# First gate tile in the attention tail, on-chip hand-over after the output projection, and one program for gate and last projection

## The diff under test

The first gate tile z is projected by PE inside `att`, in the five slots after the last unit's projection, 15 matmuls a slot, into PSUM that `comb` shares; the weights of gate tiles 0 and 1 are split in `att`. `comb` then begins with the gate of tile 0 and the product of tile 1, and turns three of the 16 state-space tiles after each gate tile from tile 1 on. At its end it loads the first two rows of the output weights for `mix`. `mix` keeps the transposed, normalised tiles on chip as high and low halves, which `front` uses where they lie; `front` reads and splits no hidden tiles any more. `glu` and `final` become one program, `close`: PE works on two output tiles for every arriving input tile, weight tiles are loaded two ahead, and the first two row tiles of the last projection take their last part straight from the gate in SBUF. The diff, cut to its core:

```diff
@@ -475,7 +472,8 @@
                 if n >= 2:
                     sp.wait_ge(w_hi, n - 1)
                     sp.wait_ge(w_lo, n - 1)
-                sp.dma_start(raw[:, n % 2], w_att[n // 3, n % 3]).then_inc(raw_in[n % 2], 16)
+                src = w_att[n // 3, n % 3] if n < 3 * UNITS else w_z[n - 3 * UNITS]
+                sp.dma_start(raw[:, n % 2], src).then_inc(raw_in[n % 2], 16)
...
@@ -522,11 +520,11 @@
 
             def store(unit):
                 g, pair = divmod(unit, PAIRS)
-                sp.wait_ge(o_out, SLOTS * (unit + 1))
-                sp.dma_start(o_scratch[g][pair], o_sb[:, unit % 2]).then_inc(o_stored, 16)
                 if pair == PAIRS - 1:
                     sp.wait_ge(expd, 4 * SLOTS * (unit + 1))
                     by_class(st[:, g % 2].rearrange("p i h s -> p i (h s)"), st_scratch[g], g, st_stored[g])
+                sp.wait_ge(o_out, SLOTS * (unit + 1))
+                sp.dma_start(o_scratch[g][pair], o_sb[:, unit % 2]).then_inc(o_stored, 16)
 
...
             for proj in range(UNITS):
-                if proj + 1 < UNITS:
-                    raw_load(3 * (proj + 1) + K_TILE)
-                    raw_load(3 * (proj + 1) + Q_TILE)
+                raw_load(3 * (proj + 1) + K_TILE)
+                raw_load(3 * (proj + 1) + Q_TILE)
...
-            for proj, s, (scoring, turning, summing) in slots():
+            z_share = -(-3 * CHUNK_MMS // SLOTS)
+            for at, (proj, s, (scoring, turning, summing)) in enumerate(slots()):
                 if summing is not None:
                     values(summing)
                 if scoring is not None:
@@ -899,9 +894,11 @@
                     value_turn(scoring // SLOTS)
                 if proj is not None:
                     project(proj, PER_SLOT * s, PER_SLOT * (s + 1))
-
-
-def combine_stage(nc, w_z, ident_d, select_d, hT, o_scratch, st_scratch, y_scratch, placed_f, f_scratch):
+                elif at < (UNITS + 1) * SLOTS:
+                    project(UNITS, z_share * s, min(z_share * (s + 1), 3 * CHUNK_MMS))
...
+
+        def turns_after(n, c):
+
+            q = NCH * (n - 1) + c
+            return q if q < FT else None
+
...
+            w_load(2)
+            w_load(3)
             sp.wait_ge(sel_out, 1)
             o_load(0)
-            o_load(1)
-            for n in range(KT):
...
+                for c in range(NCH):
+                    q = turns_after(n, c)
+                    if q is not None:
+                        f_store(q)
+                        if q + 2 < FT:
+                            f_load(q + 2)
+                if n == 1:
+                    o_load(1)
+                y_store(n - 1)
+                if n + 1 < KT:
+                    o_load(n + 1)
+            for k in range(EARLY_W):
+                sp.dma_start(early[:, k], next_w[:, k]).then_inc(early_in, 16)
             y_store(KT - 1)
+            sp.wait_ge(early_in, 16 * EARLY_W)
             sp.wait_ge(f_stored, 16 * FT)
             for c in range(NCH):
...
+            def gates(n, c):
+                lo, cnt = CHUNKS[c]
+                if n >= 1:
+                    act.wait_ge(z_done, NCH * (n - 1) + c + 1)
                 if n >= 2:
-                    act.wait_ge(z_done, NCH * (n - 1))
-                act.copy(wh[:, n % 2], raw[:, n % 2]).then_inc(w_hi, 1)
+                    act.wait_ge(y_done, NCH * (n - 2) + c + 1)
+                act.activation(gate[:, n % 2, lo:lo + cnt], zb[:, c, 0:cnt], ACT.Silu).then_inc(gated, 1)
...
-            w_split(0)
+            for c in range(NCH):
+                gates(0, c)
+            act.wait_ge(shares, 3 + GROUPS)
+            act.activation(part[:], share[:], ACT.Exp).then_inc(exps, 1)
             act.wait_ge(sel_in, 16)
             act.copy(select[:], select_raw).then_inc(sel_out, 1)
-            act.wait_ge(shares, 3 + GROUPS)
-            act.activation(part[:], share[:], ACT.Exp).then_inc(exps, 1)
-            w_split(1)
...
+            for n in range(1, KT):
+                for c in range(NCH):
+                    gates(n, c)
+                    if turns_after(n, c) is not None:
+                        f_evac(turns_after(n, c))
+                if n + 2 < KT:
+                    w_split(n + 2)
+                if n == 1:
...
-            for n in range(KT):
-                pe.wait_ge(w_lo, n + 1)
+            for n in range(1, KT):
+                if n >= 2:
+                    pe.wait_ge(w_lo, n - 1)
                 for c, (lo, cnt) in enumerate(CHUNKS):
-                    if n >= 1:
-                        pe.wait_ge(gated, NCH * (n - 1) + c + 1)
+                    pe.wait_ge(gated, NCH * (n - 1) + c + 1)
                     cols = slice(lo, lo + cnt)
                     for k in range(KT):
...
-                        f_turn(2 * n + c)
-                if n == 0:
+                    if turns_after(n, c) is not None:
+                        f_turn(turns_after(n, c))
+                if n == 1:
                     pe.wait_ge(shares, SHARES)
                     for c, (lo, cnt) in enumerate(CHUNKS):
                         for i in range(lo // P, (lo + cnt) // P):
                             last = pe.transpose(bc[0:GH, c, i * P - lo:(i + 1) * P - lo],
                                                 share[:, i].rearrange("p g h -> p (g h)"), ident[:])
                         last.then_inc(c_turned, 1)
+                    pe.wait_ge(sel_out, 1)
+                    for c in range(NCH):
+                        spread_shares(0, c)
             for c in range(NCH):
                 spread_shares(KT - 1, c)
...
+EARLY_W = 2
+EARLY_AT = 221152
+
+
+def mix_stage(nc, src, w_d, early, res, gain, res_out, hh, hl, ident_d):
...
+        more = m.sb("raw", [P, EARLY_W, D])
...
-            def tile_load(i):
+            def y_load(i):
                 if i >= 2:
                     sp.wait_ge(y_lo, i - 1)
-                    sp.wait_ge(added, i - 1)
                 sp.dma_start(yt[:, i % 2], src[i]).then_inc(y_in[i % 2], 16)
...
-            if split_w is None:
-                for k in range(KT):
-                    sp.dma_start(raw[:, k], w_d[:, k]).then_inc(raw_in[k], 16)
-            tile_load(1)
+
+            def x_load(i):
+                sp.dma_start(xr[:], res[i * P:(i + 1) * P, :]).then_inc(x_in, 16)
+
+            def w_load(k):
+                if k >= SLOTS_W:
+                    j = k - SLOTS_W
+                    sp.wait_ge(w_lo[j % 2], j // 2 + 1)
+                sp.dma_start(raw(k), w_d[:, k]).then_inc(raw_in[k], 16)
+
+            y_load(0)
...
+            def h_rest(i):
+                for h in range(2):
+                    dve.wait_ge(h_hi, 2 * i + h + 1)
+                    dve.tensor_tensor(turned_tile(hl, i, h), tb[:, i % 2, h].rearrange("p (k t) -> p k t", k=4),
+                                      f(turned_tile(hh, i, h)), ALU.subtract).then_inc(h_lo, 1)
...
-            for i in range(TILES):
-                sp.dma_start(hraw[:, i], h_scratch[i]).then_inc(h_in[i], 16)
...
-            for i in range(TILES):
-                act.wait_ge(h_in[i], 16)
-                act.copy(hh[:, :, i * P:(i + 1) * P], hraw[:, i]).then_inc(h_hi, 1)
             for n in range(NT):
...
@@ -1700,8 +1708,6 @@
             for n in range(NT):
                 pe.wait_ge(w_lo, n + 1)
...
+            def store(n):
+                sp.wait_ge(mul, MULS * (n + 1))
+                sp.dma_start(mid[:, :, n].rearrange("i p t -> p i t"), sg[:].rearrange("p (i t) -> p i t", t=P))\
+                  .then_inc(stored, 16)
...
+            for b in range(2, NB):
+                v_load(b)
+            z_load(0)
+            z_load(1)
             for n in range(KT):
-                if n + 1 < KT:
-                    sp.wait_ge(w_lo, n + 1)
-                    sp.dma_start(raw[:], w_d[n + 1]).then_inc(raw_in, 16)
                 if n >= 1:
                     sp.wait_ge(next_lo, n)
-                sp.dma_start(nraw[:], next_w[:, n]).then_inc(next_in, 16)
-                sp.wait_ge(mul, 3 * (n + 1))
-                sp.dma_start(dest[:, :, n].rearrange("i p t -> p i t"), sg[:].rearrange("p (i t) -> p i t", t=P))\
-                  .then_inc(stored, 16)
-                if n + 1 < KT:
-                    sp.dma_start(z[:], z_scratch[n + 1]).then_inc(z_in, 16)
+                sp.dma_start(nraw[:], w2_d[:, n]).then_inc(next_in, 16)
+                if n + 2 < KT:
+                    w_load(n + 2)
+                if n < KT - 1:
+                    store(n)
+                if n + 2 < KT:
+                    z_load(n + 2)
+            sp.wait_ge(stored, 16 * (KT - 1))
+            sp.dma_start(yt[0][:, 0:KT - 1], mid[0, :, 0:KT - 1]).then_inc(y_in[0], 16)
+            sp.wait_ge(done, ALL)
+            sp.dma_start(yt[1][:, 0:KT - 1], mid[1, :, 0:KT - 1]).then_inc(y_in[1], 16)
+            x_load(0)
+            sp.dma_start(g[:], gain).then_inc(gain_in, 16)
+            store(KT - 1)
+            x_load(1)
...
```

(236 more changed lines are left out.)

294 lines of the change are left out of this document (150 added, 144 removed).

## The computation

```python
h = rmsnorm(x, attn_norm)
proj = h @ attn_w_in                      # q, k, v of three groups, then z
for g, (window, dilation) in enumerate(GROUP_PATTERNS):
    outs[g], lses[g] = dilated_window_attention(rope(q), rope(k), v)
o = sum(softmax(lses)[g] * outs[g])
x = x + (o * silu(z)) @ attn_w_out        # the output projection
h = rmsnorm(x, ssm_norm)
u, z = split(h @ ssm_w_in)
y = s5_forward(u) + s5_backward(u) + d * u
g = gelu(y)
y = g * sigmoid(g @ w_glu + b_glu) * silu(z)
y = rmsnorm(x + y @ ssm_w_out, final_norm)
```

## The kernel as it stood

| what | value |
|---|---|
| median of 3 runs (lowest, highest) | 2436.84 us (2435.55, 2439.59) |
| the profiled execution, its span | 2437.28 us, 2435.4 us |
| PE busy, share of the span | 2219.4 us, 91% |
| PEld, DVE, ACT, POOL busy | 1850.8, 1108.6, 796.8, 886.6 us |
| granted PE clock, mean of the span | 0.951 |
| granted PE clock, 60 to 1310 us (attention) | 1.00 |
| granted PE clock, 1370 to 1540, 1540 to 1620 us | 0.91, 0.85 |
| granted PE clock, 2300 to 2436 us | 0.92 |

### One profiled run, no edit

How to read it: one execution, slowest core, us unless ns; L and a number is a source line. 1 busy time by engine, 2 the same in 40 slices (tenths; PEclk the granted TensorE clock), 3 DMA queues, 4 the chain that set the end, 5 groups by cost and what they waited for, 6 DMA issues and landing times. The chain is left out here.

```text
span 2435.4 us, 36279 instructions
## 1 busy us (share of the span) xinstructions
PE 2219.4 (91%) x13738; PEld 1850.8 (76%) x13738; DVE 1108.6 (46%) x2358; ACT 796.8 (33%) x2038; POOL 886.6 (36%) x1326
## 2 busy tenths in 40 slices
PE   4999999999999999999999959979699996859798
PEld 3788888888888888888888848858588775747687
DVE  6233343344434444433343424453345799844433
ACT  4233333333333333333333332232333311242221
POOL 0776666666666666651121103220011111501200
PEclk6999999999999999999999989989899998879899
DMA  4122322222223222222322157855455454944433
GB/s 160 48 59 83 92 91 87 81 81 84 89 85 95 92 83 81 81 90 59 88 60 79 33 185 259 280 201 173 186 163 171 150 179 140 275 155 156 138 128 121
DMA packets 150314, 300.77 MB, mean 123 GB/s; under 512 B 33408, under 2 KB 89472, under 8 KB 146816
## 3 DMA queue, kind: packets, MB, share of 16 engines
q1 hardware_dynamic: 150144, 298.48, 38.6%
HBM read 179.18 MB, written 87.79 MB: 110 GB/s over the span
## 5 line engine op out<-in xcount | busy, mean ns | idle before, releaser
L886 PE MATMUL att_pj<-hT_hi,att_wh 128*128 128x512 f32 (+1 forms) x1728 | 616.8, 357 | 9.7 <-DVE att_wl L732 7.7
L886 PE MATMUL att_pj<-hT_hi,att_wl 128*128 128x512 f32 (+1 forms) x1728 | 616.4, 357 | 0.0
L886 PE MATMUL att_pj<-hT_lo,att_wh 128*128 128x512 f32 (+1 forms) x1728 | 615.3, 356 | 0.0
L630 POOL TENSOR_TENSOR att_sw<-att_sw,att_rope 128x1280 f32<-128x1280 f32 x48 | 200.0, 4167 | 544.3 <-DMA att_sw<-att_t 544.1
L886 PEld LDWEIGHTS att_pj<-hT_hi,att_wh 128*128 128x128 f32 x1728 | 327.4, 189 | 59.7 <-DVE att_wl L732 9.7
L886 PEld LDWEIGHTS att_pj<-hT_lo,att_wh 128*128 128x128 f32 x1728 | 327.3, 189 | 45.1
L886 PEld LDWEIGHTS att_pj<-hT_hi,att_wl 128*128 128x128 f32 x1728 | 327.1, 189 | 43.5
L654 ACT ACTIVATE att_pr<-att_pr,att_stats 128x128 f32<-128x128 f32 (+2 forms) x480 | 213.1, 448 | 271.6 <-DVE att_stats L746 271.6
L692 ACT COPY att_t<-att_pj 128x512 f32<-128x512 f32 (+1 forms) x216 | 107.8, 507 | 319.4 <-PE att_pj L886 319.4
L609 POOL TENSOR_TENSOR att_prod<-att_power,att_ab 128x128 f32<-128x128 f32 x416 | 161.4, 419 | 8.4
L732 DVE TENSOR_TENSOR att_wl<-att_raw,att_wh 128x1024 fp32r<-128x1024 f32 x72 | 92.4, 1283 | 148.5 <-ACT att_wh L643 148.5
(11 more groups left out here) (252 smaller groups left out, 4052.8 us busy)
## 6 DMA issues: line engine op xcount, KB each, us to landing
att_raw<-in_w_att_dram SPq DMA_DIRECT2D x72, 512.0 KB, 3.5
att_sw<-att_t SPq DMA_DIRECT2D x192, 160.0 KB, 3.8
o_scratch<-att_o SPq DMA_DIRECT2D x24, 640.0 KB, 5.6
comb_o<-o_scratch SPq DMA_DIRECT2D x24, 640.0 KB, 6.4
placed_f<-att_place SPq DMA_DIRECT2D x8, 1024.0 KB, 4.4
e_scratch<-att_place SPq DMA_DIRECT2D x8, 1024.0 KB, 4.5
comb_fpre<-placed_f SPq DMA_DIRECT2D x16, 512.0 KB, 5.9
f_scratch<-comb_ft SPq DMA_DIRECT2D x16, 512.0 KB, 3.6
```

The lines of the kernel that those rows point to most:

```text
L630: pool.tensor_tensor(sw[:], sw[:], rope[:, 1], ALU.mult).then_inc(sin_done, 1)
L886: last = pe.matmul(pj[:, c % 3, 0:n], w[:, which, kt], h[:, kt, lo:lo + n], start=(r == 0), stop=(r == CHUNK_MMS - 1))
```

## Timing with the edit

Faster: a run takes 1.4% less time than it did.

The changed kernel takes 2402.26 us (median of 4, 2396.98 to 2404.32) against 2436.2 us before: a ratio of 0.9858, 95% interval 0.9842 to 0.9874, or 34 us less. The profiled execution took 2396.98 us, the quickest of the four, with a span of 2394.9 us.

What follows compares the result with a forecast made beforehand. PE was taken to bound the kernel, busy for 91% of the span and losing time at seams. Savings of 9 + 2 + 6 + 11 + 2 + 15 = 45 us, plus 2 of clock, made 2390 us, range 2372 to 2411.

Steps and rivals of the forecast that it cites:

- The seam before the last projection: Between gate and last projection: 15.8 us nearly vanish, as PE goes on with the first row tile already split; 15 less.
- The gate itself: Gate in the merged last program: 11 us less from a second product at the start, 2 less from waits.
- a second output tile in the gaps between arriving input tiles: Start of the gate: tile 1's 14 us shrink to 1.8, later splits cost 1 back; 11 us less.
- the late weights: Gate: the third tile's weights come late, set against low-half waits that mostly go; 2 us less together.
- waits for low halves: Gate: PE's waits such as 1.96 us mostly go; with the third tile's late weights, 2 us less.
- Moving a gate tile into the attention tail: Attention and combination: 7 us more in the tail, 14 and 7 less in combination and seam, 5 more for shares; net 9 less.
- the shares of the three groups: Combination, between tiles 1 and 2: uncovered wait of 4.8 us plus three exposed rounds, about 5 us more.
- The seam before the output projection: Before the output projection: early weights shorten 14.9 us by about 2.
- The on-chip hand-over: Front: no reading and splitting of hidden tiles, first weights still loaded and split; 15.5 us become about 9.5, 6 less.
- The extra clock: Whole kernel: fewer pauses should give 2 us of granted clock.
- The way to end slower: Attention tail hides nothing (7 us more), gate-store waits reach PE in six tiles, about 8 us each: 2445 us; slower 0.04.

## Afterwards

### Why the prediction came out as it did

The forecast was 2390 us, 46 less; measured were 34 less, inside its range of 2372 to 2411, and the chances leaned the right way. The merged last program gave what was forecast, in part by another route, and moving a gate tile cost where a gain was forecast.

**The main cause of the gain is the merged last program.** With gate and last projection put back as two programs the kernel took 2434.3 us against 2402.3: 32 of the 34 us. The seam before the last projection (PE's idle stretch between the two programs), forecast to shrink by 15, went from 15.76 to 0.19 us of idle PE, since its first row tile is split while the gate still runs. The gate itself, forecast 13 us shorter, went from 141.8 to 129.7 us.

**But the gate's 12 us did not come by the step that was named; that the size fits is luck.** The forecast said that a second output tile in the gaps between arriving input tiles saves most of a tile's 14 us. With one tile at the start, as before, the changed kernel took 2402.7 us and its gate 129.3 us: that step is worth nothing. In the traces the second tile saves PE 13.8 us later on; it gives back 3.8 us in a longer start, 7.9 in a wait for the third tile's weights and 2.6 in a lower granted clock after that wait (0.52 in the ten us around its end). The forecast had named the late weights, but counted on 2 us less in all; 8.5 us of waits for low halves went, and 7.9 came. Taking their wait away changed nothing either (2403.4 us), as PE then waited 4.7 us for the first sigmoid and 3.1 at the end: ACT, before it does the first sigmoid or splits those weights, casts a row of the last projection's weights, whose load was queued behind two others. What did shorten the gate is the weight tiles loaded two ahead: PE's waits for low halves went (8.5 us before, 2.48 and 1.96 among them). With the two programs put back, the seven tiles after the first took 112.9 us, 7.9 of them such waits, at a granted clock of 0.94; with one program, and one tile at its start, they took 96.6 us without a wait, at 1.00 (the first tile, which waits for its inputs, took 2.7 us more). This is read from traces; no kernel changed the weight loads alone.

**The step that failed in the sum is the combination.** Moving a gate tile into the attention tail was forecast at 9 us less: 7 more in the tail (about 6.3 in the two traces, PE's last attention matmul ending at 1424.6 instead of 1418.3; with attention put back as before it ended at 1421.8 in another execution, so this size is rough), 7 less at the seam (16.82 to 9.95), 14 less in the combination and 5 more for the shares of the three groups, which nothing covers any more. The combination should have come to 156 - 14 + 5 = 147 us; it took 158.8. The sum left out that the change also bunches the state-space turns (loading, transposing and storing of small tiles), three after a gate tile instead of two. The second turn's copy by ACT waits for the store of the first, the third turn's load is issued right behind that store, and both stand behind some 3 MB of other traffic; at one such place ACT stood 6.14 us and PE 3.22 us. PE waited 7.6 us for turns in all, and the granted clock of the combination was 0.90 instead of 0.95: 0.66 in the ten us from 1530, after the wait of 3.22, where it was 1.00 with two turns a tile and no wait. With two turns a tile and nothing else changed, the combination took 147.2 us and the kernel 2387.5 us. With attention and combination put back as before it took 2393.7 us. So this part of the change, as built, made the kernel 8.5 us slower, where 9 less were forecast; with the turns spread it is worth 6.

**The rest came as forecast.** The seam before the output projection, 2 less: 14.87 to 11.91 us. The on-chip hand-over, 6 less: from the output projection's first matmul to the state-space program's first, 143.6 us became 137.2. The first two rest on the two traces; no kernel took them away by themselves. The kernels of the experiments leave them some 10 us together, an estimate by difference (34 less in all, of which 32 went with the merged program, and 8.5 lost in the combination). The extra clock, 2 us: the last projection took 117.8 instead of 120.4 us, at 0.98 instead of 0.95; with two programs again it took 120.1, so this is part of the 32. Nor was it tried to cover the wait for the shares, 4.85 us.

**The way to end slower** that the forecast named, an attention tail that hides nothing and waits for the gate's stores in six tiles, did not come: the tail hid about half, as assumed, and in those six tiles PE did not wait at all after the first one had begun. What did cost, the bunched turns, it did not name.

### What to carry to other kernels

When a change regroups side work to fit a new loop, price that work too: three small turns after a tile instead of two cost 15 us here, on a queue where their stores and loads stood behind 3 MB, with an ACT that did nothing else until a store had landed. Before PE is given work ahead, look at what it needs next and when that can be ready: here one tile done early met weights that were not split yet and a slower clock after the wait. Where the data allow it, let the next program's first operands be made while the last one still runs: of all the parts, that seam paid most.

### What the hardware showed that was not expected

A 512 KB store that lands in a median of 3.6 us released its waiter only 10.6 us after its issue when it stood behind some 3 MB of other transfers of the same queue. A wait of 7.88 us of PE cost more than itself: the granted clock was 0.52, close to the lower level of 1.2 GHz, in the ten us around its end, and the six tiles behind it took 2.6 us longer than at full clock. The combination with bunched turns took 158.3, 158.8, 161.8 and 162.9 us in four traces, and its kernels spread over 4 to 18 us from execution to execution; with the turns spread, four executions lay within 1.1 us. That the bunching is the cause is not shown: the kernel before, with two turns a tile, spreads over 5 to 8 us too.
